# A fused two-layer decoder trunk: where ScalarE fetches its function table, keeps an expert's rows and splits the next ones at the border of two experts

### What is the reference?

```python
def swiglu(t, w1, w3, w2):
    return (jax.nn.silu(t @ w1) * (t @ w3)) @ w2

def moe_swiglu(h, router_w, w1, w3, w2):
    ...
    top_v, top_i = lax.top_k(logits, TOP_K)
    wts = jax.nn.softmax(top_v, axis=-1)
    gates = jnp.sum(jax.nn.one_hot(top_i, N_EXPERTS, dtype=F32) * wts[..., None], axis=1)
    out = jnp.zeros_like(t)
    for e in range(N_EXPERTS):
        out = out + gates[:, e:e + 1].astype(t.dtype) * swiglu(t, w1[e], w3[e], w2[e])
    return out.reshape(B, S, D)
```

### What was edited?

ScalarE begins each expert with a silu of one column into a scratch cell. The copy of the old rows out of PSUM moves from quarter 4 to quarter 12, and the store of them to quarter 13. ScalarE splits the next expert's rows at quarter 80 instead of 83, and VectorE at 82 instead of 83 (`LAST_Q[("up", NCH - 1)]` is 75).

```diff
-            def keep_rows(e):
+            def keep_rows():
 
                 nc.scalar.activation(ye_sb.rearrange("p (n a) -> p n a", n=2), PS[:, 4:6, :], ACT.Copy).then_inc(sem("ye_kept"), 1)
+
+            def send_rows(e):
+
                 act.wait_ge(sem("ye_kept"), e + 1)
                 act.dma_start(ye_rows[bass.ds(e, 1), :, :].rearrange("o p d -> (o p) d"), ye_sb).then_inc(sem("ye_stored"), 16)
 
             def first_round_expert(e, last):
                 ps, following = moe_pass(e, 0), moe_pass(e + 1, 0)
+
+                nc.scalar.activation(small[:, 60:61], eps[:, 0:1], ACT.Silu)
                 for q in range(AHEAD, PASS_Q):
                     extras(ps, q)
-                    if q == 4:
+                    if q == 12:
 
                         act.wait_ge(sem("w_used"), ps.split(0))
-                        keep_rows(e)
+                        keep_rows()
+                    if q == 13:
+                        send_rows(e)
...
-                    if not last and q == PASS_Q - 1:
+                    if not last and q == LAST_Q[("up", NCH - 1)] + SPLIT + 1:
                         act.wait_ge(sem("w_used"), ps.split(LAST_Q[("up", NCH - 1)]))
                         expert_hi(e + 2)
                     moe_hi(ps, q)
...
-                    if not last and q == PASS_Q - 1:
+                    if not last and q == LAST_Q[("up", NCH - 1)] + SPLIT + 3:
                         expert_lo(e + 2)
                     moe_lo(ps, q)
```

### What does the profiler show before the change?

The page is one execution under the profiler, slowest core; times in us unless marked ns, Lnnn a source line. Parts: engine busy times, 40 slices in busy tenths (PEclk is TensorE's granted clock), DMA queues, the critical chain, the costliest instruction groups (busy, mean ns, idle before and its releaser), DMA issues.

```text
span 1621.1 us, 22851 instructions
## 1 busy us (share of the span) xinstructions
PE 1519.3 (94%) x7293; PEld 1263.4 (78%) x7293; DVE 1351.9 (83%) x1573; ACT 1121.8 (69%) x1395; POOL 33.7 (2%) x47
## 2 busy tenths in 40 slices
PE   3888889999999995999999999999999999999996
PEld 2777777888788874888888888887887887888884
DVE  6898677888766754998988988988988998999996
ACT  3565554444455745888888888888888888888874
POOL 1000000000000001000000000000000000001000
PEclk8899989999989996999999999999999999999998
DMA  9986388999835434999999999999999999999990
GB/s 348 383 284 197 102 292 287 334 330 327 286 90 171 141 95 174 367 378 373 383 375 366 390 370 376 382 369 378 374 379 375 377 376 371 382 359 375 396 347 28
DMA packets 226595, 506.00 MB, mean 312 GB/s; under 512 B 16962, under 2 KB 17220, under 8 KB 226532
## 3 DMA queue, kind: packets, MB, share of 16 engines
q1 hardware_dynamic: 219360, 485.55, 83.2%
q0 software_dynamic: 4224, 13.75, 2.4%
q10 hardware_dynamic: 2948, 5.90, 0.9%
HBM read 498.05 MB, written 7.09 MB: 312 GB/s over the span
## 4 chain that ended last, share of the span: by engine, by line
PE 80%; DVE 11%; ACT 5%; issue 3%; DMA 1%; ACTq 0%; SPq 0%; DVEq 0%
PE PS L1512 25%; PE PS L1514 24%; PE PS L1513 24%; PE PS L1517 3%; DVE w_lo L942 3%; PE PS L1823 2%; ACT w_hi L552 2%; DVE area L1002 1%; DVE grow L1002 1%; DMA raw<-in_ada_w 1%; DVE area L1044 1%; ACT xn L572 1%; DVE area L1089 0%; DVE xs L1092 0%; ACT L802 0%
## 5 line engine op out<-in xcount | busy, mean ns | idle before, releaser
L942 DVE TENSOR_TENSOR w_lo<-raw,w_hi 128x1024 fp32r<-128x1024 f32 x604 | 721.6, 1223 | 135.7 <-ACT w_hi L552 118.7
L552 ACT ACTIVATE w_hi<-raw 128x1024 fp32r<-128x1024 f32 x604 | 629.1, 1058 | 242.3 <-PE PS L1514 231.1
L1512 PE MATMUL PS<-w_hi,hT_hi 128*128 128x512 f32 x1280 | 510.3, 399 | 26.3 <-DVE area L1044 8.1
L1514 PE MATMUL PS<-w_hi,hT_lo 128*128 128x512 f32 x1280 | 503.2, 393 | 0.0
L1513 PE MATMUL PS<-w_lo,hT_hi 128*128 128x512 f32 x1280 | 502.9, 393 | 0.0
L1512 PEld LDWEIGHTS PS<-w_hi,hT_hi 128*128 128x128 f32 x1280 | 243.2, 190 | 84.7 <-issue 14.2
L1514 PEld LDWEIGHTS PS<-w_hi,hT_lo 128*128 128x128 f32 x1280 | 243.0, 190 | 51.9
L942 DVE TENSOR_TENSOR w_lo<-area,w_hi 128x1024 fp32r<-128x1024 f32 x224 | 266.0, 1222 | 20.7 <-ACT w_hi L552 15.7
L1513 PEld LDWEIGHTS PS<-w_lo,hT_hi 128*128 128x128 f32 x1280 | 243.6, 190 | 49.3 <-issue 0.2
L552 ACT ACTIVATE w_hi<-area 128x1024 fp32r<-128x1024 f32 x224 | 233.2, 1060 | 33.6 <-PE PS L1514 33.4
L1512 PE MATMUL PS<-w_hi,sT_hi 128*128 128x512 f32 x560 | 222.6, 397 | 0.9 <-DVE sT_lo L1269 0.9
(11 more groups left out here) (228 smaller groups left out, 1016.0 us busy)
## 6 DMA issues: line engine op xcount, KB each, us to landing
raw<-in_moe_w SPq DMA_DIRECT2D x448, 512.0 KB, 5.5
area<-in_moe_w SPq DMA_DIRECT2D x224, 512.0 KB, 5.5
raw<-in_ada_w SPq DMA_DIRECT2D x96, 512.0 KB, 5.8
raw<-in_ffn_w SPq DMA_DIRECT2D x84, 512.0 KB, 5.2
raw<-in_w_in SPq DMA_DIRECT2D x56, 512.0 KB, 5.3
raw<-in_w_out SPq DMA_DIRECT2D x16, 512.0 KB, 3.5
ye_rows_dram<-area ACTq DMA_DIRECT2D x8, 512.0 KB, 5.8
grow<-in_ada_b POOLq DMA_DIRECT2D x4, 512.0 KB, 7.7
```

The source lines that it names most:

```text
L552: nc.scalar.activation(w_hi[:, w % SPLIT, :], src, ACT.Copy).then_inc(sem("hi_ready"), 1)
L942: nc.vector.tensor_tensor(w_lo[:, w % SPLIT, :], src, w_hi[:, w % SPLIT, :], ALU.subtract).then_inc(sem("raw_used"), 1)
L1512: nc.tensor.matmul(dst, a_hi, b_hi, start=start, stop=False, skip_group_check=True)
L1514: return nc.tensor.matmul(dst, a_lo, b_hi, start=False, stop=stop, skip_group_check=True)
```

### How fast was the old version?

| | |
|---|---|
| median of 3 executions | 1618.66 us (1616.34 to 1620.33) |
| the profiled execution | 1622.88 us, span 1621.1 us |
| TensorE matmul busy | 1519.3 us, 94% |
| VectorE busy | 1351.9 us, 83% |
| ScalarE busy | 1121.8 us, 69% |
| memory traffic | 506 MB, mean 312 GB/s |
| chain that ended last | PE 80%, DVE 11%, ACT 5%, issue 3%, DMA 1% |

### What happened to the run time?

The kernel now needs 0.67% less time.

The changed kernel took 1609.77 us (median of 12 runs, 1604.77 to 1615.21), the kernel before 1618.87 us on the same chip (12 runs, 1616.34 to 1623.92). The ratio is 0.9933, 95% interval 0.9921 to 0.9946: 0.67% faster. It is not the quotient of the two medians, which is 0.9944: the difference of the medians is 9.1 us, that of the means 10.8 us (1619.98 and 1609.22), and the interval stands for 8.7 to 12.8 us.

A forecast was written before the change was run, and what follows sets the result against it. Where the change acts, TensorE sets the time. Both stops at a border should go: 6 x 1.47 + 0.3 = 9.1 us, 1618.7 - 9.1 = 1609.6 us, range 1606.8 to 1614.0.

The forecast's parts named there:

- TensorE, with ScalarE waiting for it and not for transfers: Inside an expert TensorE needs 1.36 us a quarter, ScalarE 1.06, VectorE about 1.2; ScalarE mostly waits for TensorE's buffer release.
- 1.47 us on each of six borders: Behind each loop border TensorE loses 0.72 and 0.53 us, plus about 0.11 us for the slow step behind each stop.
- The stop of the first expert: In expert 0 the trace shows a small TensorE wait, about 0.3 us, which should go.
- quarter 3's parts would just be ready: Behind a border, ScalarE's split ends near 1005.2, VectorE's part near 1006.4; TensorE wants it near 1006.8 us.
- The silu: The tiny silu behind the one load at the loop's head takes some 0.2 us.
- the 1.61 us would fit at quarters 12 to 14: Keeping and sending old rows delays quarters 12 to 14, still ready over 1 us before TensorE wants them.
- The slower way that the prediction named: At quarter 15 the 1.61 us uses up the lead; TensorE stops some 2 us in eight experts: 1625.6 us; slower 0.02.
- The earlier split of the next rows: Splitting the next expert's rows at the new quarters moves within slack; no size given.

### Why was the prediction right?

It forecast 1609.6 us (1606.8 to 1614.0), 9.1 us under the kernel before; 1609.77 us was measured, and the medians lie 9.1 us apart. That both agree so closely is partly luck: the means lie 10.8 us apart, and the interval of the ratio stands for 8.7 to 12.8 us. The mechanism, and 9.1 us at six borders, are seen in the traces.

**The main cause.** TensorE sets the pace inside an expert, and behind each of six borders of two experts it stopped twice, because ScalarE, which may be four weight quarters ahead, used its lead up: 1.28 us of table load, 1.61 us of keeping and sending the finished rows, and 1.28 us of a second load, all ahead of its split of quarter 7. The change takes the 1.61 us to quarters 12 and 13, and the stops are gone: with the later copy and store alone and both table loads kept, the kernel took 1608.87 us against 1619.15 us, ratio 0.9930 (0.9913 to 0.9946), the same as with all three parts (0.9933).

**What bounds the stretch.** The prediction said TensorE, with ScalarE waiting for it and not for transfers. From 1000 to 1470 us TensorE was busy for 466.29 us before and 470.00 us after. In that stretch the DMA engines show a busy share of 1.01 before and 1.02 after, which might look like a limit, yet they moved 374 and then 381 GB/s. And from 800 to 1500 us of the kernel before, SyncE, which starts the weight transfers, waited 418.5 us for VectorE to be done with a raw quarter:

```profile
SPq L421 <- DVE w_lo L942: 418.5, 486, 2.2
```

**The size of a border.** The prediction put 1.47 us on each of six borders: 0.72 + 0.53 us in which TensorE started nothing, and 0.11 us twice, for the longer step behind each stop. The distance of the borders went from 119.95 to 118.43 us, 1.52 us each. The missing 0.05 us lies in the steps behind the slow one: the six steps from 1008.89 to 1010.39 us take 1.50 us, where a quarter takes 1.36, so each stop carries 0.14 us and not 0.11. The stop of the first expert, put at about 0.3 us, was 0.56 - 0.23 + 0.11 = 0.44 us by the same reckoning (the step from 653.22 to 653.78 us) and is gone after the change; it is too small to be told in the measured times.

**The one load that stays.** The prediction said that quarter 3's parts would just be ready, with 0.4 us to spare. VectorE ends at 998.82 + 1.23 = 1000.05 us, TensorE's matmul begins at 1000.50. Two things that it did not count make this thinner. TensorE started 0.05 to 0.06 us behind VectorE's end in every stop looked at (1007.61 + 1.23 = 1008.84 and 1008.89 us in the kernel before), which leaves 0.39 us; and the matmul's weight load begins at 1000.28 already, which leaves 0.17 us for that. How thin it is was shown by putting one more load into the changed kernel, 1.50 us with its one-column operation: 1618.18 us, 8.4 us slower. TensorE stood still for 1.10 us (1.50 - 0.39 is 1.11) and lost 1.21 us with the slow step, at each of seven borders. The silu was estimated at 0.2 us and takes 0.20.

```profile
998.82 1.23 DVE L949 TENSOR_TENSOR w_lo<-raw,w_hi 128x1024 fp32r<-128x1024 f32 x1 [0.79 <-ACT w_hi L552]
1000.28 0.19 PEld L1519 LDWEIGHTS PS<-w_hi,hT_hi 128*128 128x128 f32 x1
```

**The new place of the old work.** The prediction said that the 1.61 us would fit at quarters 12 to 14 with over 1 us left. VectorE's parts of quarters 12 and 13 end at 1011.69 and 1012.82 us, and TensorE begins these quarters at 1013.10 and 1014.57, so 1.41 and 1.75 us are left. The work also shrank: between the copy and the start of the store ScalarE now splits quarter 12, so it no longer sits out the 0.60 us in which it waited for its own copy, and only the copy's 0.91 us (1008.47 to 1009.38) is left of the 1.61 us. The slower way that the prediction named, a stop at quarter 15, did not come: VectorE's part of it ends at 1016.68 us and TensorE begins it at 1017.29, the same 0.6 us ahead as before the change (1024.51 and 1025.12).

**What it had not separated.** The prediction gave the gain to the load and the moved rows together. One by one they are not additive. With one load fewer and nothing else changed the kernel took 1614.55 us, ratio 0.9969 (0.9957 to 0.9981), with one stop of 0.91 us left at a border. With the later copy and store alone it took 1608.87 us, the whole 0.7%. So, once the rows are moved, taking one load away gains nothing that the measured times can tell. The trace of the kernel with the rows moved and both loads shows what is left of it: at six borders and in the first expert one weight load of TensorE waited 0.26 us for VectorE, and one step took 0.33 us for 0.23, some 0.7 us in all. The earlier split of the next rows, which the prediction put within slack, changed nothing by itself: 1619.21 us, ratio 1.0003 (0.9988 to 1.0018).

**The price of a load.** The Trainium skill, "ScalarE: Activation LUTs", section "What ACT_TABLE_LOAD costs", gives 1283 ns for a load and about 1380 ns of drain with it, 2.66 us for a switch. The first figure is the trace's (1283 ns). The second is not seen here: before the change the split ahead of the load ended at 1001.57 + 1.06 = 1002.63 us and the next one began at 1003.95, 1.32 us for the switch. The measurement decides. The Trainium skill, "ScalarE activation tables: per-element evaluation and per-set limits", section "Table sets in the compiler and the runtime", says that loads are placed per block. The traces fit that: each pass of the loop opened with a load for an operation (L552) that runs without one behind the silu's load, and with a silu put first, one load of the two was left.

### What carries over to other kernels?

Where a helper engine that idles on average feeds the busiest one through a few buffers, list its extra work in order and hold the running sum against the lead; here only the excess cost time, so two burdens that stand close together are best pulled apart, and one of them may then be nearly free. Move what has a late deadline (here a result that had to be out of PSUM by quarter 16, where the down matmuls begin, was fetched at quarter 4) before trying to make it cheaper. Then read what margin is left, and read it at the weight load, which comes ahead of its matmul: here 0.4 us to the matmul and 0.2 us to its weight load, and 1.5 us of new work at the same place took the whole gain back.

### What did the runs show that was not expected?

A second load of 1.28 us per border cost nothing that the measured times can tell once the rows were moved (1608.87 us with it, 1609.77 us without). With the rows at their old place, taking it away gained 0.31%, 5.0 us; and a load put back into the changed kernel, at the head of the expert, cost 8.4 us.

After every stop of TensorE at a border, however short, the next step took 0.33 to 0.34 us for 0.23, at a granted clock that stayed at 1.00 (2.4 GHz) from 985 to 1015 us, around the border. The same step appears with the later copy and store alone (1006.03 to 1006.36), where no matmul waits in the profile. There it is the weight load that waited, 0.26 us for VectorE, and started together with its matmul instead of 0.22 us ahead; in the stops of the other kernels it starts together with its matmul as well (both at 1008.89 in the kernel before). So the longer step goes with a weight load that was not done ahead. That it is the whole reason is not shown, as no run changed the one without the other; but for reading a profile it says that a list of matmul waits alone can miss the last tenth of a microsecond of a late supplier.
